# Fused encoder layer on eight cores: down product two steps behind, h without bias in three blocks, first loads and first work in order of use, scans behind a key chunk

**Profile.** The page is one execution under the profiler, slowest core; times in us unless marked ns, Lnnn a source line. Parts: engine busy times, 40 slices in busy tenths (PEclk is TensorE's granted clock), DMA queues, the critical chain, the costliest instruction groups (busy, mean ns, idle before and its releaser), DMA issues.

```text
span 610.1 us, 8647 instructions; the slowest of 8 cores (607.0 to 610.1 us)
## 1 busy us (share of the span) xinstructions
PE 526.8 (86%) x3151; PEld 474.4 (78%) x3151; DVE 438.1 (72%) x729; ACT 331.5 (54%) x498; POOL 182.8 (30%) x319
## 2 busy tenths in 40 slices
PE   1278999796999669999978989969999999999980
PEld 1268977695878569988768878768999999999970
DVE  3688799979687586631368855568888887887836
ACT  3468999997587606610356652037555555555420
POOL 1366768758260340450023341002110000000002
PEclk9568999898999979999979999979999999999997
DMA  8913060000003324340002045065655555554201
GB/s 248 307 39 104 1 208 0 2 1 2 0 1 91 109 69 136 107 139 0 9 35 74 32 111 200 0 213 176 207 204 176 180 200 176 184 193 174 104 0 69
DMA packets 18368, 65.29 MB, mean 107 GB/s; under 512 B 2179, under 2 KB 2579, under 8 KB 18326
## 3 DMA queue, kind: packets, MB, share of 16 engines
q1 hardware_dynamic: 18326, 64.75, 32.4%
HBM read 63.69 MB, written 1.05 MB: 106 GB/s over the span
## 4 chain that ended last, share of the span: by engine, by line
PE 58%; DVE 14%; ACT 11%; issue 6%; POOL 5%; DMA 3%; SPq 1%; POOLq 0%; DVEq 0%; ACTq 0%
PE pair L190 14%; PE pair L191 14%; PE pair L192 13%; PE pair L1512 9%; PE pair L1465 5%; DVE xc L983 2%; DMA z<-in_x 2%; DVE neg_max L1176 2%; POOL hT_lo L561 2%; ACT z L774 1%; ACT probs L855 1%; PE pair L1408 1%; POOL state L597 1%; ACT hT_hi L725 1%; DVE h_part L970 1%
## 5 line engine op out<-in xcount | busy, mean ns | idle before, releaser
L190 PE MATMUL pair<-h1T_hi,ffn_hi 128*128 128x258 f32 x352 | 100.8, 286 | 0.5 <-DVE h1T_lo L1223 0.5
L191 PE MATMUL pair<-h1T_lo,ffn_hi 128*128 128x258 f32 x352 | 100.2, 285 | 0.0
L192 PE MATMUL pair<-h1T_hi,ffn_lo 128*128 128x258 f32 x352 | 100.1, 284 | 0.0
L933 DVE TENSOR_TENSOR ffn_lo<-raw,ffn_hi 128x1024 fp32r<-128x1024 f32 x66 | 80.3, 1219 | 7.0 <-ACT ffn_hi L717 6.9
L717 ACT ACTIVATE ffn_hi<-raw 128x1024 fp32r<-128x1024 f32 x66 | 69.3, 1053 | 7.4 <-DMA raw<-in_weights 7.1
L700 POOL TENSOR_SCALAR up<-up,cols 128x2 f32<-128x2 f32 x44 | 17.1, 389 | 174.6 <-ACT up L909 174.5
L190 PEld LDWEIGHTS pair<-h1T_hi,ffn_hi 128*128 128x128 f32 x352 | 67.4, 191 | 1.5 <-DVE h1T_lo L1223 0.6
L191 PEld LDWEIGHTS pair<-h1T_lo,ffn_hi 128*128 128x128 f32 x352 | 67.7, 192 | 0.9
L192 PEld LDWEIGHTS pair<-h1T_hi,ffn_lo 128*128 128x128 f32 x352 | 67.2, 191 | 0.0
L190 PE MATMUL pair<-hT_hi,wxl_hi 128*128 128x384 f32 (+2 forms) x160 | 58.3, 364 | 3.6 <-DVE wxl_lo L933 1.8
L192 PE MATMUL pair<-hT_hi,wxl_lo 128*128 128x384 f32 (+2 forms) x160 | 57.6, 360 | 0.0
(11 more groups left out here) (197 smaller groups left out, 1403.9 us busy)
## 6 DMA issues: line engine op xcount, KB each, us to landing
raw<-in_weights SPq DMA_DIRECT2D x95, 512.0 KB, 3.5
z<-in_x SPq DMA_DIRECT2D x16, 512.0 KB, 7.8
gain<-in_ln_g SPq DMA_DIRECT2D x2, 512.0 KB, 8.0
shift<-in_ln_b SPq DMA_DIRECT2D x2, 512.0 KB, 8.5
out<-z SPq DMA_DIRECT2D x2, 512.0 KB, 2.7
gain<-in_ln_in_g SPq DMA_DIRECT2D x1, 512.0 KB, 10.8
shift<-in_ln_in_b SPq DMA_DIRECT2D x1, 512.0 KB, 12.2
b_out<-in_b_out SPq DMA_DIRECT2D x1, 512.0 KB, 5.2
```

The lines of the kernel that those rows point to most:

```text
L190: pe.matmul(out, w_hi, x_hi, start=start, stop=False)
L191: pe.matmul(out, w_hi, x_lo, start=False, stop=False)
L192: return pe.matmul(out, w_lo, x_hi, start=False, stop=stop)
L933: step = v.tensor_tensor(out=lo, in0=src, in1=f32(hi), op=ALU.subtract)
```

**Starting point.**

| what | value |
|---|---|
| time before, median of 3 runs | 611.86 us (611.48 to 622.64) |
| profiled execution: its own time | 611.93 us |
| profiled execution: span of the slowest core | 610.1 us |
| spans of the eight cores | 607.0 to 610.1 us |
| PE (TensorE) busy | 526.8 us, 86% of the span |
| DVE (VectorE) busy | 438.1 us, 72% |
| ACT (ScalarE) busy | 331.5 us, 54% |
| POOL (GpSimd) busy | 182.8 us, 30% |
| HBM read, written | 63.69 MB, 1.05 MB |

**Task.**

```python
ALPHA = (2 * DEPTH) ** 0.25            # DEPTH = 1, SEQ = 2048, D_MODEL = 1024, D_FF = 2816

def rg_lru(x, w_a, b_a, w_x, b_x, lam):
    xb = x.reshape(bsz, s, N_LRU_BLOCKS, LRU_BLOCK)
    r = jax.nn.sigmoid(jnp.einsum('bshi,hij->bshj', xb, w_a).reshape(bsz, s, D_LRU) + b_a)
    i = jax.nn.sigmoid(jnp.einsum('bshi,hij->bshj', xb, w_x).reshape(bsz, s, D_LRU) + b_x)
    log_a = -LRU_C * r * jax.nn.softplus(-lam)
    a = jnp.exp(log_a)
    u = jnp.sqrt(-jnp.expm1(2.0 * log_a)) * (i * x)
    _, h = lax.associative_scan(combine, (a, u), axis=1)      # h[t] = a[t] * h[t-1] + u[t]
    return h

def hybrid_mixer(x, w_in, b_in, rel_table, lconv_w, lconv_b, w_a, b_a, w_x, b_x, lam, w_out, b_out):
    z = x @ w_in + b_in
    q, k, v, xl, gl = jnp.split(z, [D_ATTN, 2 * D_ATTN, 3 * D_ATTN, 3 * D_ATTN + D_LRU], axis=-1)
    y_attn = chunk_band_attention(q, k, v, rel_table)         # own chunk of 64 and 8 before it, 8 heads
    xl = causal_dwconv(xl, lconv_w, lconv_b)                  # width 4
    y_lru = rg_lru(xl, w_a, b_a, w_x, b_x, lam) * jax.nn.gelu(gl)
    return jnp.concatenate([y_attn, y_lru], axis=-1) @ w_out + b_out

def conv_gated_ffn(x, w_up, b_up, fconv_w, fconv_b, w_down, b_down):
    u = causal_dwconv(x @ w_up + b_up, fconv_w, fconv_b)      # width 3
    val, gate = jnp.split(u, 2, axis=-1)
    return (jax.nn.gelu(gate) * val) @ w_down + b_down

def reference(x, ...):
    h = layer_norm(x, ln_in_g, ln_in_b)
    mix = hybrid_mixer(h, w_in[0], ...)
    h = layer_norm(ALPHA * h + mix, ln1_g[0], ln1_b[0])
    ffn = conv_gated_ffn(h, w_up[0], ...)
    return layer_norm(ALPHA * h + ffn, ln2_g[0], ln2_b[0])
```

**Modification.**

- `FFN_SLOTS` goes from 10 to 11 and the hidden tiles from 2 to 3 (`HID`): the down product runs two steps behind the up products instead of one.
- In the first three blocks (`PLAIN`) h is kept without the layer norm's bias: VectorE writes the low part directly, and GpSimd's addition falls away. The bias is split once into two extra columns beside block 0; the first four products have 258 columns instead of 256, and the extra column becomes the bias of the evacuations.
- The multiplications of the decay by `keep` at each sequence start fall away; instead ScalarE's square root is done in pieces of 256 tokens with a scale of 0 or 0.25 (`alive`).
- At the start the loads are issued in another order (first weight tile ahead of the identity, the fourth ahead of two x tiles, gain and shift much later), the second x tile is normalised by VectorE, weight splitting and h alternate, block 0 is turned tile by tile, and block 1 is turned after the first products rather than between them.
- The third key chunk moves ahead of the g chunks, so that it is the chunk whose products follow the last scans in PROJECT; the residual rows (`res`) come later.
- In the output stage the second tile is turned ahead of the last half product. At the end the two layer norms are interleaved, and the second tile is stored in two halves.

```diff
+PLAIN = 3
...
-CHUNKS = [("k", 0), ("k", 1), ("g", 0), ("g", 1), ("k", 2), ("g", 2), ("g", 3), ("q", 0), ("q", 1), ("q", 2),
+CHUNKS = [("k", 0), ("k", 1), ("k", 2), ("g", 0), ("g", 1), ("g", 2), ("g", 3), ("q", 0), ("q", 1), ("q", 2),
...
-FFN_SLOTS = 10
+FFN_SLOTS = 11
+HID = 3
...
            ("scan", 16), ("scan", 17), ("scan", 18), ("scan", 19), ("zero", 0),
-           ("chunk", 2), ("w", 9), ("group", 4), ("chunk", 3), ("w", 10), ("group", 5),
-           ("res", 0), ("res", 1), ("res", 2),
-           ("chunk", 4), ("group", 6), ("w", 11), ("group", 7), ("chunk", 5), ("w", 12), ("group", 8),
+           ("chunk", 2), ("group", 4), ("w", 9), ("group", 5), ("chunk", 3), ("w", 10), ("group", 6),
+           ("res", 0), ("chunk", 4), ("w", 11), ("group", 7), ("chunk", 5), ("w", 12), ("group", 8),
...
+           ("res", 1), ("w", 20), ("group", 15), ("value", 0), ("res", 2), ("res", 3)
+           ] + [("value", j) for j in range(1, KT)]
...
+        if b == 0:
+            return [(1, k) for k in (range(0), range(0), range(0, 4), range(4, KD))[c]]
         return [(b + 1, 2 * c), (b + 1, 2 * c + 1)] if b + 1 < NBLK else []
...
             for t in TILE_OF_BLOCK[0]:
                 load_x(t)
+            load_job(0)
             sp.dma_start(ident[:, :], io["ident"]).then_inc(ident_in, 16)
-            for j in range(3):
-                load_job(j)
-            for t in TILE_OF_BLOCK[1]:
+            load_job(1)
+            load_x(TILE_OF_BLOCK[1][0])
+            load_job(2)
+            load_job(3)
+            for t in TILE_OF_BLOCK[1][1:]:
                 load_x(t)
-            load_job(3)
             load_job(4)
             for t in TILE_OF_BLOCK[2][:2]:
                 load_x(t)
-            for dst, name in ((gain0, "ln_in_g"), (shift0, "ln_in_b")):
-                sp.dma_start(dst[:, :], io[name].partition_broadcast(P)).then_inc(rows_in, 16)
...
                 sp.wait_ge(turned, KD * (b - 1))
                 for t in TILE_OF_BLOCK[b]:
                     load_x(t)
+            for dst, name in ((gain0, "ln_in_g"), (shift0, "ln_in_b")):
+                sp.dma_start(dst[:, :], io[name].partition_broadcast(P)).then_inc(rows_in, 16)
             load_job(6)
             load_job(7)
             sp.wait_ge(conv_done, UNITS)
...
-            for i in range(2):
-                sp.wait_ge(y_ready, i + 1)
-                sp.dma_start(out[bass.ts(i, P), :], RES[i]).then_inc(out_stored, 16)
-            sp.wait_ge(out_stored, 32)
+            sp.wait_ge(y_ready, 1)
+            sp.dma_start(out[bass.ts(0, P), :], RES[0]).then_inc(out_stored, 16)
+            for half in range(2):
+                at = bass.ts(half, D // 2)
+                sp.wait_ge(y_ready, 2 + half)
+                sp.dma_start(out[bass.ts(1, P), at], RES[1][:, at]).then_inc(out_stored, 16)
+            sp.wait_ge(out_stored, 48)
...
-                i = KD * b + k
+                if b < PLAIN:
+                    return
+                i = KD * (b - PLAIN) + k
                 pool.wait_ge(h_part_done, i + 1)
                 g.tensor_scalar(hT_lo[:, k, h_cols(b)], h_part[:, i % 2, 0:BLOCKS[b][1]], 1.0,
...
+                if s < NA:
+                    extra = bank(2 + s % 2)[:, n:n + 1]
+                    own.did(nc.scalar.activation(xl_bias[:, 0, c:c + 1], extra, ACT.Identity,
+                                                 bias=col("b_in", 3 * NA + c)))
+                    own.did(nc.scalar.activation(conv0[:, 0, c:c + 1], extra, ACT.Identity,
+                                                 scale=col("taps", NA * (CW - 1) + c), bias=conv0[:, 1, c:c + 1]))
+                    own.wait()
+                late = int(b >= PLAIN)
+                bias = col("b_in", 3 * NA + c) if late else xl_bias[:, 0, c:c + 1]
                 nc.scalar.activation(xl[:, s % 2, CW - 1:CW - 1 + n], bank(2 + s % 2)[:, 0:n], ACT.Identity,
-                                     bias=col("b_in", 3 * NA + c)).then_inc(xl_in, 1)
+                                     bias=bias).then_inc(xl_in, 1)
 
                 if s >= 3:
                     act.wait_ge(xc_lo_done, s - 2)
                     act.wait_ge(recur_ready, s - 2)
                 nc.scalar.activation(xc[s % 3][:, 0:n], bank(2 + s % 2)[:, 0:n], ACT.Identity,
-                                     scale=col("taps", NA * (CW - 1) + c), bias=conv0[:, c:c + 1]
+                                     scale=col("taps", NA * (CW - 1) + c), bias=conv0[:, late, c:c + 1]
...
-                nc.scalar.activation(state[:, :, 0:n], state[:, :, 0:n], ACT.Sqrt, scale=0.25
-                                     ).then_inc(root_done, 1)
+                b0 = BLOCKS[b][0]
+                for i in range(b0 // OWN, (b0 + n - 1) // OWN + 1):
+                    at = slice(max(OWN * i - b0, 0), min(OWN * i + OWN - b0, n))
+                    step = nc.scalar.activation(state[:, :, at], state[:, :, at], ACT.Sqrt, scale=col("alive", i))
+                step.then_inc(root_done, 1)
...
+            act.wait_ge(consts_in, 16)
+            for at in range(2):
+                step = nc.scalar.activation(hT_hi[:, :, BLOCKS[0][1] + at], cols[:, COLS["b0"]:COLS["b0"] + KD], ACT.Copy)
+            step.then_inc(b0_split, 1)
             act.wait_ge(soft_act, 1)
             nc.scalar.activation(soft[:, 1, :], soft[:, 0, :], ACT.Exp, scale=-1.0).then_inc(soft_act, 1)
-            for n in range(N0):
-                normalise(n)
+            normalise(0)
             weights_hi(0)
-            weights_hi(1)
-            normalise(N0)
-            weights_hi(2)
             for k in range(KD):
                 h_high(0, k)
-                if k == 3:
-                    weights_hi(3)
+                if k % 2 and k < KD - 1:
+                    weights_hi((k + 1) // 2)
             done_norm = N0 + len(TILE_OF_BLOCK[1])
-            for n in range(N0 + 1, done_norm):
-                normalise(n)
+            normalise(N0)
             weights_hi(JOB_GATES)
...
+                if s == 0:
+                    for n in range(N0 + 1, done_norm):
+                        normalise(n)
...
+                if b < PLAIN:
+                    v.scalar_tensor_tensor(hT_lo[:, k, h_cols(b)], turn_bank(i)[:, 0:n], col("g0", k),
+                                           f32(hT_hi[:, k, h_cols(b)]), ALU.mult, ALU.subtract
+                                           ).then_inc(h_plain_done, 1)
+                    return
...
-                for o, i in STARTS[b]:
-                    own.did(v.tensor_scalar(decay[:, c, o:o + 1], decay[:, c, o:o + 1], col("keep", i), None,
-                                            ALU.mult))
-                own.wait()
...
+            biases()
+            dve.wait_ge(b0_split, 1)
+            for at in range(2):
+                step = v.tensor_tensor(out=hT_lo[:, :, BLOCKS[0][1] + at], in0=cols[:, COLS["b0"]:COLS["b0"] + KD],
+                                       in1=f32(hT_hi[:, :, BLOCKS[0][1] + at]), op=ALU.subtract)
+            step.then_inc(b0_split, 1)
+            rates_start()
             for n in range(N0):
                 stats_of(n)
-            biases()
-            weights_lo(0)
-            weights_lo(1)
+            z1 = z_slot(NORM_ORDER[1])
+            dve.wait_ge(z_coef, 2)
+            v.tensor_scalar(z1, z1, rstd[:, 1, :], z_shift[:, 1, :], ALU.mult, ALU.add).then_inc(z1_ready, 1)
             done_norm = N0 + len(TILE_OF_BLOCK[1])
-            stats_of(N0)
-            for k in range(KD):
-                h_partial(0, k)
-                if k == 1:
-                    for n in range(N0 + 1, done_norm):
-                        stats_of(n)
-            weights_lo(2)
-            weights_lo(3)
+            for j in range(4):
+                weights_lo(j)
+                h_partial(0, 2 * j)
+                h_partial(0, 2 * j + 1)
+                if j == 1:
+                    stats_of(N0)
+            for n in range(N0 + 1, done_norm):
+                stats_of(n)
             rates()
             weights_lo(JOB_GATES)
...
+                        if half:
+                            turn_low(1)
...
-                if i:
-                    turn_low(i - 1)
+                if i == 1:
+                    turn_low(0)
...
-            for i in range(2):
+
+            def add_down(i):
                 dve.wait_ge(down_tile, i + 1)
                 own.did(v.tensor_tensor(out=RES[i], in0=RES[i], in1=pair[2 + i][:, :], op=ALU.add))
                 own.wait()
-                mean_and_var(RES[i], P, i, var2)
-                layer_norm(RES[i], P, i, gain2, shift2, (var2, rstd2), i + 1, y_ready)
+
+            def centre(i):
+                dve.wait_ge(var2, i + 1)
+                own.did(v.scalar_tensor_tensor(RES[i], RES[i], mean_var[:, i, 0:1], gain2[:, :], ALU.subtract,
+                                               ALU.mult))
+                own.wait()
+
+            def scale(i, parts):
+                dve.wait_ge(rstd2, i + 1)
```

(119 more changed lines are left out.)

21 lines of the change are left out of this document (10 added, 11 removed).

**Predicted.** TensorE was taken as the limit in the feed-forward stage, 526.8 us of work in 610.1 us, gains lying in its idle time: 9 + 3 + 5 + 2 + 1 + 1.5 = 21.5 us gives 590.4; predicted 591 us, range 583 to 600.

**Effect.** The edit saved 1.1% of the run time.

The changed kernel takes 605.48 us (median of 4 runs, 604.66 to 606.91), against 611.76 us for the kernel before measured beside it: the ratio is 0.9894, 95% interval 0.9879 to 0.9909. It is faster by 6.3 us, about 1%; the forecast was 591 us with a range of 583 to 600.

The account below looks back on a forecast made before the run.

Parts of the forecast that it names:

- what was promised at its first product: At the start, with work in order of use: TensorE's first real product some 7 to 9 us earlier than 23.20 us.
- Start, 9 us to the end of block 0: First 60 us: about 9 us of the earlier start survive to block 0's end, as VectorE's work there hardly shrinks.
- Missing bias and small decay products, 3 us over the remaining blocks: Recurrent stage after block 0: dropping GpSimd's additions and the small decay products gives 3 us more.
- Gap behind the scans, 5 us: Projections: a key chunk fills more of TensorE's 10.4 us wait for a weight chunk's low part than a g chunk, 5 us.
- Hidden tile, 2 us: Feed-forward: TensorE's waits for the hidden tile, 2.3 us, nearly all saved, counted as 2 us.
- Earlier turn of the second output tile, 1 us: Output stage: turning the second tile earlier gives 1 us.
- End, 1.5 us: End of the kernel: interleaving and the half store shorten it by 1.5 us.
- The other side: Start stays bound by x tiles' arrival and VectorE's added normalisation; the rest pays 9 us: 603 us; within 2% given 0.14.

**Why the prediction was wrong.**

**Main cause.** The direction was right and the size was not: forecast 591 us, a gain of 21 us; measured 605.5 us, a gain of 6.3 us (0.9894). More than half of the forecast, 12 us, was to come from the start and from the missing bias in the recurrent stage. The start did win what was promised at its first product, which came 8.8 us earlier (14.37 against 23.20 us), and the first unit (a unit is a block's product with one of four column groups of weights) was evacuated, that is, copied out by ScalarE, 13.9 us earlier. But the change also moved the turning (transposing on TensorE) of block 1 from ahead of the first products (two column groups a unit) to behind the third and fourth product (four groups a unit). With the old placing put back, and with it the normalising of all x tiles of block 1 ahead of the first evacuation, but all else kept, the kernel took 598.6 us, a ratio of 0.9770 instead of 0.9894: 0.0124 of 612 us, 7.6 us, lost by that one part. The later parts of the change alone, with the start and the bias as before, gave 0.9865, so the start and the missing bias together won nothing. With the turns put back the whole gain was 14.1 us and not 21; what is still missing stands in the points below.

**How it costs that much.** Turned ahead of the product, a group of block 1 is split by ScalarE and VectorE while TensorE works on the product. Turned behind it, the product is already done and nothing fills TensorE while four groups go through two banks, each pair waiting for the low part of the one before; ScalarE's stream has the high parts of these groups, the gates and an x tile ahead of the product's evacuation, so unit 2, whose product was done at 38.08 us, was evacuated at 45.30; and the convolution of that unit stands ahead of the next low parts on VectorE, so the next pair of turns waited 3.49 us again. The evacuations of the first four units were 10.3, 11.4 and 8.9 us apart, against 6.9, 5.1 and 5.1 before the change and 6.9, 5.5 and 5.5 with the turns put back. The first of the three gaps is of another kind: unit 1's product was done at 27.08 us, but ScalarE's stream had four x tiles ahead of its evacuation and stood 3.41 us waiting for GpSimd's shift (`z_shift`) of one of them. Busy time in these stretches, in the columns of the profile (stretch, its length, PE, PEld, DVE, ACT, POOL, then granted clock, DMA share, GB/s), first the changed kernel:

```profile
30.00:45.00 15.00, 10.81 (x77) 10.42 (x78) 9.62 (x22) 9.32 (x18) 4.98 (x13) 0.80 0.01 2
45.00:60.00 15.00, 7.61 (x34) 6.90 (x33) 9.48 (x20) 11.31 (x25) 3.76 (x9) 0.66 0.29 105
```

then the same with the turns put back:

```profile
30.00:45.00 15.00, 13.70 (x94) 12.95 (x93) 13.88 (x30) 12.97 (x27) 6.37 (x18) 0.79 0.09 37
45.00:60.00 15.00, 12.49 (x77) 12.25 (x76) 11.84 (x26) 12.05 (x27) 5.50 (x13) 0.89 0.32 107
```

In the changed kernel no engine is full and the DMA engines stand nearly still in the first stretch: this is a chain through the written orders of three engines, not a lack of any engine or of data. TensorE was busy for 18.4 us of 30 and for 26.2 with the turns put back. The idle time is paid twice, since the clock granted from 45 to 60 us was 0.66 of full speed instead of 0.89: after the idle time before 53.79 us eight transposes took 1.97 us, against 1.14 us for the same eight with the turns put back. The two levels show in the matmuls: after the idle time before 33.10 us, unit 2's first matmuls of 258 columns came every 0.21 us (1.2 GHz), the later ones every 0.12 us (2.4 GHz). The Trainium skill, "TensorE: Matmul & The Clock Gate", Part 1, has these two levels and the lower one as that of an idle array; the trace agrees with both.

**The other suspects.** Each was tried in the changed kernel (0.9894, unit 4 evacuated at 63.11 us). Putting the first convolution ahead of the next statistics left unit 4 where it was (63.20 us, ratio 0.9870). Evacuating first on ScalarE made unit 1 earlier (28.64 us) and unit 4 later (64.84), ratio 0.9890. Turning one product earlier, with the convolution first, gave 0.9833 against 0.9870 without that turn, 2.4 us. Taking the last x tile of block 2 one unit earlier on top of it cut TensorE's wait for it (4.87 to 1.41 us) and won nothing (0.9845). Each single wait in the chain, once shortened, was replaced by the next; what broke the chain was to put the turns back whole. That putting them back also normalises all x tiles of block 1 ahead of the first evacuation belongs to that experiment; the two weren't tried apart. How much of the 7.6 us is due to the order and how much to two groups a unit instead of four is open too; one place in the order, with four groups kept, was worth the 2.4 us above.

**Point by point.**

- *Start, 9 us to the end of block 0.* It was 0.3 us (unit 3 evacuated at 54.54 against 54.86 us). The failed step is "about 9 us to survive to the end of block 0": I took VectorE's work as the only limit and costed the move of the turns at nothing. With the turns put back, unit 3 stands at 49.66 us instead of 54.86 before the change, 5.2 us earlier, so even then 9 us was too much.
- *Missing bias and small decay products, 3 us over the remaining blocks.* From unit 4 to unit 19 the kernel lost 0.7 us, and 0.6 us between units 3 and 4: nothing was won. (Units 4 to 19 took 118.4 us before and 119.1 after; seven variants of the changed kernel with the same code in these units took 117.9 to 119.4, so 0.7 us is no clear loss either.) The missing additions do pay: with the bias kept in two of the three blocks the kernel took 608.5 us, 2.1 us more by the ratios. What I left out is the price of the replacements. ScalarE's square root, cut into pieces for the new scale, took 2.38 us instead of 1.92 in one block, and 1.76 instead of 1.49 in another (in the four blocks of these units together 1.1 us more). The cut is not the whole of it: where a block is still one piece, it took 1.16 us instead of 1.06 with the new scale. Here the row of the kernel before, then that of the changed one:

```profile
134.05 1.92 ACT L765 ACTIVATE state<-state 128x2048 f32<-128x2048 f32 x1
```

```profile
134.28 2.38 ACT L811 ACTIVATE state<-state,cols 128x512 f32<-128x512 f32 x3
```

  With the bias kept in two blocks units 4 to 19 took 120.8 us, so by these traces the missing bias pays 1.7 us there and the rest of the change costs 2.4, both rough by the spread above. The square root explains at most half of the 2.4; the other half is open.
- *Gap behind the scans, 5 us.* Right: TensorE's wait for the low part of the weight chunk behind the scans fell from 10.4 to 5.1 us, and from the last unit to the first scores of the attention the changed kernel gained 4.5 us. VectorE splits the next chunk 2.4 us later than before (219.85 against 217.47 us), but TensorE has by then done a key chunk instead of a g chunk.
- *Hidden tile, 2 us.* Right: between the last turn of h1 and the first addition of the down product 2.5 us were won (193.8 to 191.3 us), and TensorE's waits for the hidden tile, 2.3 us before, are gone.
- *Earlier turn of the second output tile, 1 us.* It was -0.3 us. TensorE's wait for the halo rows' layer norm is 4.9 us before and after: that norm follows the last half product, and the eight transposes now stand ahead of it, so they only changed places.
- *End, 1.5 us.* From the first addition to the end of the span it was 15.4 us before and 14.8 after, 0.6 us won. Of VectorE's two waits for GpSimd's root, 0.83 and 0.82 us, interleaving removed the first; otherwise VectorE does the same pieces one after another.
- *The sum.* 0.3 - 0.6 - 0.7 + 4.5 - 0.3 + 2.5 + 0.6 = 6.3 us, the whole difference of the two spans.
- *The other side.* My strongest rival had the start bound by the arrival of x tiles and VectorE's added work, left 9 us for the rest and gave 603 us. Its number came close, but not its reason: with the turns put back and the same loads and the same VectorE work the start paid (0.9770 against 0.9865 with the later parts alone).

**What to carry to other kernels.**

When a change makes the first work earlier, forecast the end of the pipeline's fill, not its first product: follow every engine's written order through the first few units and look for work that waits for what stands behind it elsewhere. In this kernel the turning of the next block belonged ahead of the long product, so that the split on the other engines ran under it; moved behind, it put three engines one after another, and TensorE's clock fell on top. And where removing one wait only brings up the next, put back whole moves of the change, not single instructions.

**What the runs showed of the hardware.**

A tiny GpSimd instruction, 2 elements a partition, took 0.27 us in the median before the change and 1.27 us after it (17.1 and 50.0 us for all 44), though its code is the same. Two steps behind, it lands beside VectorE's splitting of a weight tile. GpSimd before the change, while VectorE stood idle:

```profile
509.29 0.27 POOL L700 TENSOR_SCALAR up<-up,cols 128x2 f32<-128x2 f32 x1 [5.40 <-ACT up L909]
```

GpSimd and VectorE in the changed kernel:

```profile
505.42 1.32 POOL L733 TENSOR_SCALAR up<-up,cols 128x2 f32<-128x2 f32 x1 [1.44 <-ACT up L957]
```

```profile
505.38 1.22 DVE L981 TENSOR_TENSOR ffn_lo<-raw,ffn_hi 128x1024 fp32r<-128x1024 f32 x1
```

It ends just after the other (506.74 against 506.60 us), as if it had waited for it. The kernel before shows the same where the two happen to meet: begun at 425.77, 440.83, 443.70 and 449.38 us, later and later within such a VectorE instruction, it took 1.05, 1.01, 0.90 and 0.36 us and ended 0.13 us after it each time. The Trainium skill, "GPSIMD Engine Reference", section 1 (Specifications), says that GpSimd's path to SBUF is shared with VectorE, with contention for instructions with two SBUF inputs; the trace agrees, and shows that it can hold back a 0.27 us instruction for about 1 us. No run was made to isolate it. With the down product two steps behind it cost no wait on TensorE.
